# Convolution pieces dealt over five head pairs, the layer norm two pairs from the end, and the mix's loads issued earlier

## The diff under test

The convolution's pieces are dealt over pairs 0 to 4 instead of 0 to 5. The layer norm starts at unit 16 of pair 5 instead of unit 22 of pair 6, and so ends in pair 6. The projections of pair 6 are dealt over the first 14 units of pair 5, and those of pair 7 over pair 6 from its ninth unit or so on, behind the sums of the layer norm, which hold two banks. The `ycs` load keeps its place at the end of the layer norm, now in pair 6; the first mix weights are loaded once the last projection of values is done, at the end of pair 6. Pair 7 carries attention alone. The amount of arithmetic is unchanged.

```diff
-CONV_PAIRS = 6
-LN_AT = 22
+CONV_PAIRS = 5
+LN_PAIR = 5
+LN_AT = 16
...
-        span = UNITS_A_PAIR if fc + 1 < NP - 1 or fc < 0 else LN_AT - 3
+        span = LN_AT - 2 if fc == LN_PAIR else UNITS_A_PAIR
+        skip = upto[LN_AT + 36 - UNITS_A_PAIR] if fc == LN_PAIR + 1 else 0.0
...
-                unit = -1 if fc < 0 else UNITS_A_PAIR * fc + unit_of((sofar + p / 2) / cost * upto[span - 1])
+                unit = -1 if fc < 0 else UNITS_A_PAIR * fc + unit_of(skip + (sofar + p / 2) / cost * (upto[span - 1] - skip))
...
-    for t in range(2):
-        events.append(dict(kind="st", c=0, g=t, pos=pos, nb=2, n=len(events), unit=UNITS_A_PAIR * (NP - 2) + LN_AT + 17 * t + 16, parts=0))
-        pos += 2
+        if fc == LN_PAIR:
+            for t in range(2):
+                events.append(dict(kind="st", c=0, g=t, pos=pos, nb=2, n=len(events), unit=UNITS_A_PAIR * fc + LN_AT + 17 * t + 16, parts=0))
+                pos += 2
...
+            if kind == "v" and c == NP - 1 and g == 4:
+                pool.wait_ge(s_fp, en + 1)
+                for b in range(2):
+                    pool_mix_weights(pool, b)
...
-        LN0 = UNITS_A_PAIR * (NP - 2) + LN_AT
+        LN0 = UNITS_A_PAIR * LN_PAIR + LN_AT
...
-                    pe.matmul(ring(e["pos"]), negblock[:], ycb[c % 2][:], start=c == 0, stop=c == NHT - 1)
+                    mm = pe.matmul(ring(e["pos"]), negblock[:], ycb[c % 2][:], start=c == 0, stop=c == NHT - 1)
+                    if c == NHT - 1:
+                        mm.then_inc(s_fp, 1)
...
                     if i + 4 == 2 * NHT:
-                        pool_mix_weights(pool, 0)
                         pool.wait_ge(s_yo, 64 * 8)
                         for kc in range(KC):
                             pool.dma_start(out=ycs[:, kc, :], in_=ycs_d[:, kc, :]).then_inc(s_ycl, 16)
-                        pool_mix_weights(pool, 1)
```

## What the kernel has to compute

```python
D_MODEL, SEQ, N_META, CONV_WIDTH, N_HEADS, HEAD_DIM, D_FF = 1024, 2048, 16, 31, 16, 64, 2816

u = rms_norm(h, pre_mix_g[l])                 # h: 16 meta tokens, then x: 2064 rows
p = u @ w_in[l]                               # GLU (2048), q, k, v (3 x 1024), gates (2048)
...
def conformer_conv(u_glu, dw_w, dw_b, ln_g, ln_b, w_out):
    a, gate = jnp.split(u_glu, 2, axis=-1)
    u = a * jax.nn.sigmoid(gate)
    y = depthwise_conv(u, dw_w) + dw_b        # 31 taps, causal
    y = jax.nn.silu(layer_norm(y, ln_g, ln_b))
    return y @ w_out

def stick_breaking_block(q_blk, k_pre, v_pre, q_start):
    z = q k^T / 8                             # strictly causal mask
    sp = jnp.where(mask, jax.nn.softplus(z), 0.0)
    r = lax.cumsum(sp, axis=3, reverse=True)
    a = jnp.exp(jnp.where(mask, z - r, -jnp.inf))
    return a @ v

mix = (g_conv * y_conv + g_attn * (y_attn @ w_attn_out[l])) @ w_o[l]
h = h + rms_norm(mix, post_mix_g[l])
u = rms_norm(h, pre_ffn_g[l])
a, b = jnp.split(u @ w_ffn_in[l], 2, axis=-1)
h = h + rms_norm((jax.nn.silu(a) * b) @ w_ffn_out[l], post_ffn_g[l])
```

## The kernel as it stood

| | before |
|---|---|
| median of 3 runs | 1926.46 us (1923.97 to 1933.58) |
| the profiled execution | 1926.42 us, span of its slowest core 1924.9 us |
| spans of the 8 cores | 1901.0 to 1924.9 us |
| PE, DVE, ACT busy over the span | 79%, 61%, 52% |
| granted TensorE clock by core | 0.871 to 0.883 |

### Profiler output for the unedited kernel

The page is one execution under the profiler, slowest core; times in us unless marked ns, Lnnn a source line. Parts: engine busy times, 40 slices in busy tenths (PEclk is TensorE's granted clock), DMA queues, the critical chain, the costliest instruction groups (busy, mean ns, idle before and its releaser), DMA issues.

```text
span 1924.9 us, 31413 instructions; the slowest of 8 cores (1901.0 to 1924.9 us)
## 1 busy us (share of the span) xinstructions
PE 1512.6 (79%) x9926; PEld 679.9 (35%) x10056; DVE 1176.7 (61%) x1500; ACT 1003.0 (52%) x1541; POOL 232.3 (12%) x331
## 2 busy tenths in 40 slices
PE   3898788778888788855332269999599999999998
PEld 2434234233333333431110024444244444444443
DVE  3498699898998989987779733333333223242222
ACT  5676567676766667777787611111344234253211
POOL 3101011101010110011232301110011000000000
PEclk9777789898988899975555579999799999999999
DMA  8887969677879587677777874423668163343231
GB/s 175 102 111 126 99 112 119 106 123 110 121 108 123 94 116 117 113 156 147 156 157 129 180 103 44 44 23 66 208 178 238 71 235 132 129 178 111 108 110 44
DMA packets 425744, 236.79 MB, mean 123 GB/s; under 512 B 375520, under 2 KB 400224, under 8 KB 417904
## 3 DMA queue, kind: packets, MB, share of 16 engines
q0 software_dynamic: 121840, 134.76, 34.1%
q1 hardware_dynamic: 303744, 100.02, 29.3%
HBM read 179.53 MB, written 34.60 MB: 111 GB/s over the span
## 4 chain that ended last, share of the span: by engine, by line
PE 45%; DVE 19%; issue 11%; DMA 10%; ACT 7%; SPq 6%; DVEq 1%; POOL 1%; ACTq 0%; POOLq 0%
PE pp L1196 15%; DVE left L887 15%; PE pp L1012 11%; PE pp L1208 8%; DMA attT<-att 5%; SPq L938 4%; PE pp L533 3%; DMA ls<-yc_d 2%; DVE att L908 2%; SPq L927 2%; PE pp L1170 2%; ACT nt L807 1%; PE pp L784 1%; DMA wsl<-wffin_bf 1%; ACT tk L810 1%
## 5 line engine op out<-in xcount | busy, mean ns | idle before, releaser
L887 DVE TENSOR_TENSOR_SCAN left<-nt,left 128x513 bf16<-128x513 f32 x384 | 478.6, 1288 | 4.9 <-ACT nt L807 4.5
L810 ACT ACTIVATE tk<-pp 128x1024 bf16<-128x1024 f32 (+2 forms) x320 | 287.8, 900 | 207.0 <-DVE att L908 205.5
L807 ACT ACTIVATE nt<-pp 128x1024 f32<-128x1024 f32 (+2 forms) x320 | 289.2, 904 | 63.2 <-PE pp L756 35.3
L1196 PE MATMUL pp<-u2T,wsl 128*128 128x512 bf16 x1378 | 308.8, 381 | 13.4 <-DVE hT L1318 6.5
L752 PE MATMUL pp<-kp,qp 64*128 64x512 bf16 (+3 forms) x640 | 132.6, 408 | 146.8 <-ACT tk L810 129.0
L908 DVE TENSOR_TENSOR att<-tk,left 128x1024 bf16<-128x1024 bf16 (+2 forms) x320 | 202.8, 634 | 67.2 <-DMA attT<-att 67.0
L887 DVE TENSOR_TENSOR_SCAN left<-nt 128x129 bf16<-128x129 f32 (+3 forms) x256 | 197.2, 813 | 35.5 <-ACT nt L807 35.3
L1196 PEld LDWEIGHTS pp<-u2T,wsl 128*128 128x128 bf16 x1408 | 137.0, 98 | 180.3 <-issue 20.6
L1318 DVE TENSOR_TENSOR hT<-pp,sl 128x512 bf16<-128x512 f32 x88 | 60.2, 690 | 226.1 <-PE pp L1196 218.5
L533 PE MATMUL pp<-uT,wsl 128*128 128x512 bf16 (+1 forms) x615 | 144.4, 368 | 16.2 <-ACT yst L568 6.8
L1208 PE MATMUL pp<-wfo,hT 128*128 128x512 bf16 x690 | 151.8, 379 | 5.7 <-DVE hT L1318 5.0
(11 more groups left out here) (116 smaller groups left out, 1673.0 us busy)
## 6 DMA issues: line engine op xcount, KB each, us to landing
wsl<-wffin_bf POOLq DMA_DIRECT2D x44, 1024.0 KB, 5.6
wsl<-wo_bf POOLq DMA_DIRECT2D x16, 1024.0 KB, 6.3
wffin_bf<-w_ffn_in POOLq DMA_DIRECT2D x22, 512.0 KB, 7.8
xt<-x SPq DMA_DIRECT2D x16, 512.0 KB, 5.7
yc_d<-yst POOLq DMA_DIRECT2D x32, 256.0 KB, 3.3
ls<-yc_d POOLq DMA_DIRECT2D x32, 256.0 KB, 3.6
la<-yc_d POOLq DMA_DIRECT2D x32, 256.0 KB, 6.1
h<-x SPq DMA_DIRECT2D x16, 512.0 KB, 6.6
```

The source lines that it names most:

```text
L807: act.activation(out=nt[k % 3][:, :, 512 - w:512], in_=z[:, :, 512 - w:512], func=AF.Sigmoid, scale=-0.125).then_inc(s_nt, 2)
L810: act.activation(out=tk[k % 3][:, :, 512 - w:512], in_=z[:, :, 512 - w:512], func=AF.Sigmoid, scale=0.125).then_inc(s_tk, 1)
L887: dve.tensor_tensor_scan(out=left[:, par, i, hh, 513 - w:514][:, ::-1], data0=nt[k % 3][:, hh, 512 - w:513][:, ::-1], data1=nt[k % 3][:, h ...
L1196: mm = pe.matmul(bank(2 * r + k), w[:, kc, 256 * k + fi * 128:256 * k + (fi + 1) * 128], u2T[g % 2][:, kc, :], start=kc == 0, stop=kc == K ...
```

## Timing with the edit

The edit saved 0.95% of the run time.

| | before | after |
|---|---|---|
| median of 6 runs | 1930.57 us | 1913.31 us |
| ratio after to before | | 0.9905, 95% interval 0.988 to 0.993 |
| the profiled execution | 1926.42 us | 1908.13 us |
| mean span of the 8 cores in it | 1914.5 us | 1898.3 us |

The change made the kernel 0.95% faster, some 18 us. Two of the six runs after (2021.27 and 2028.21 us) fell in a slower state that one die of the chip shows now and then whatever the kernel, and the ratio leaves them out; the other four took 1908.13 to 1914.45 us.

What follows compares the result with a forecast made beforehand. VectorE was taken to bound the time where the change acts, so only stalls could be gained. +20 +32 +33 -80 = +5 us, less a few us of steadier clock, gave +1: 1927 us, range 1895 to 1956.

Steps and rivals of the forecast that it cites:

- +20 us for pairs 0 to 4: Pairs 0 to 4: a fifth more convolution adds some 9 us of TensorE work a pair; half shows, +4 us each.
- The rival that the prediction named: Pairs 0 to 4 turn TensorE-bound and show all 9 us each, +45 instead of +20: 1952 us; no chance of its own.
- A few us of steadier clock: Denser pairs: a steadier clock takes a few us off the +5 us sum, leaving +1.
- +32, +33 and -80 us: Pair 5 with the norm's start 142 us, pair 6 with its end 167 us, pair 7 as bare attention 110 us.
- the collision of the mix's loads with the last transposes: Last 31 us of attention: loads collide with transposes, one wait 14.9 us; this tail should go, counted in pair 7's 80.

## Afterwards

### Why the prediction was wrong

**The outcome.** The forecast was no change (+1 us); the kernel became 0.95% faster (ratio 0.988 to 0.993), attention 17.6 us shorter by the mean of the cores. The median after, 1913.31 us, lies within the range given; the direction was missed.

**The main cause.** In pairs 0 to 5 VectorE and what feeds it set the pace, and TensorE had room. A fifth more convolution in pairs 0 to 4 therefore cost nothing in sum: 607.9 us before, 606.3 after, and 600.9 to 603.7 in four other kernels with the same dealing. Single pairs moved both ways, as VectorE's work in them did: on core 3 pair 0 went from 125.9 to 128.9 us with VectorE busy 114.2 and then 117.2, pair 4 from 125.0 to 117.4 us with VectorE busy 113.9 and then 110.9. What pair 5 lost by giving up its share was real, 111.5 to 105.4 us. With the convolution alone dealt anew, the kernel took 0.993 of its time (0.990 to 0.996): most of the gain. That TensorE doesn't set the pace of pairs 0 to 4 in the changed kernel was shown by leaving out half of the tap matmuls: TensorE was busy 476 instead of 525 us, and these pairs took 603.1 instead of 606.3 us. That VectorE sets it is read from its busy time, 563 of 611 us before; on core 3 each of pairs 0 to 5 before and 0 to 4 after was 6 to 12 us longer than what VectorE was busy in it. No run gave VectorE less to do, and none gave the DMA engines more room, whose busy share was 0.81 in these pairs and whose transposes VectorE waited for most.

**The step that failed.** The prediction read that VectorE is the fuller engine (112 of 120 us busy, TensorE 95) and still expected half of the added TensorE work, 9 us a pair, to lengthen the pairs: +20 us for pairs 0 to 4. They changed by -1.6 us. The term was too large in both its factors: on core 3 TensorE's busy time in the five pairs grew by 11.2 us, not 45, and none of that showed. Two readings of the trace before stood against the term. On core 3 pairs 2 and 3, with a sixth of the convolution each, took 115 and 118 us at a granted clock of 0.90 and 0.91, and VectorE alone was busy 108 and 112 of them:

```profile
330.52:445.78 115.26, 91.70 (x854) 40.17 (x854) 108.06 (x140) 80.17 (x116) 11.10 (x12) 0.90 0.73 110
445.78:564.11 118.33, 96.87 (x872) 42.24 (x872) 112.03 (x142) 80.98 (x118) 19.70 (x18) 0.91 0.79 116
```

And the list of what VectorE waits for in pairs 0 to 4 has 35.3 us for DMA transposes, 15.0 for ScalarE and 2.3 for TensorE, before the change:

```profile
DVE att L908 <- DMA attT<-att: 35.3, 14, 5.6
DVE left L887 <- ACT nt L807: 15.0, 5, 10.8
DVE leftm L872 <- DVE carry L868: 3.3, 19, 0.2
DVE ubf L581 <- PE pp L533: 2.3, 3, 0.8
```

Here the work added to an engine that this list hardly names was free while that engine had room. The room was not endless: with a quarter of the convolution in each of pairs 0 to 3 they took 500.5 us instead of 489.7. TensorE was then busy 450 of 503 us, as much as VectorE, and VectorE's waits for it in these four pairs rose from 1.6 to 7.0 us; those for transposes rose too, from 27.5 to 33.8 us, so the cost need not be TensorE's alone. The rival that the prediction named, that these pairs become bound by TensorE and cost 9 us each, didn't come at a fifth, and at a quarter the cost was 2.7 to 4 us a pair.

The Trainium skill, "Perfetto Trace Analysis", section "Identifying the Most-Contended Engine", says that the engine with the highest occupancy is the one to optimize first, and warns that the busy share of matmuls is a poor measure of how far TensorE is from its peak. The runs agree with both: VectorE was the fullest engine of pairs 0 to 4, and 48 us less work for TensorE gave nothing there; and TensorE, called busy 513 of 611 us, took 447 more matmuls in the same time and showed only 11.2 us more, though part of that is the clock that rose.

**The clock.** "A few us of steadier clock" was right in sign: the granted clock of pairs 0 to 4 rose from 0.87 to 0.94 of the higher level, 2.4 GHz, with the added matmuls in them. In pair 0 of core 3 it rose from 0.78 to 0.96, and TensorE was busy 107.9 us with 992 matmuls after 114.1 us with 867; four of the eight cores were at 0.78 to 0.79 there before the change, the others at 0.92 to 0.94. The rise helped to keep the added work small on TensorE, and the outcome may hang on it: at the busy time that a matmul of pairs 0 to 4 took before, 4995 of them would come to 564 us (an estimate, 513.4 x 4995 / 4548), as full as VectorE. No run has the denser dealing at the lower clock. And in pair 0 the low clock went with more time: before the change the four cores at the low clock took 121.8 to 127.0 us for it, the others 119.3 to 123.1.

**Pairs 5 to 7.** Forecast +32, +33 and -80 us, measured +38.5, +25.7 and -80.2; the sum forecast was -15, measured -16.0. The sum was right by luck: the misses of pairs 5 and 6, +6.5 and -7.3 us, cancel, and the reason was partly wrong. The prediction took the collision of the mix's loads with the last transposes as gone with the move. The collision moves along: with the loads put back to the end of pair 7 that pair took 10.7 us more and pair 6 8.4 us less, and the kernel took 0.9893 of the time before, no worse than with the loads early. A transpose took 7.6 us beside the loads and 3.1 us ahead of them, and pairs 5 to 7 differ by 3.5 us between the two places.

**How the 16 us of pairs 5 to 7 divide.** 8.2 us come with the convolution (6.1 in pair 5 itself). 4.2 come from the start of the layer norm at unit 16 of a pair rather than 22, and 3.5 from the early loads. That the layer norm lies a pair earlier gives 0.1. These parts are from single executions and from pair lengths averaged over cores; the timings (intervals of 0.3% either way) can't tell 4 us, and three executions with the changed pairs 5 to 7 agree within 1.3 us, so the 0.1 is nothing and the 3.5 is clear of the scatter, but not by much. They don't simply add either: with a start at unit 22 of pair 5 and the loads early, pairs 5 to 7 took 427.3 us, no less than with the convolution alone dealt anew. Why unit 16 is better than 22 stays open.

### What to carry to other kernels

Before charging work that moves onto a second-busiest engine, list what the busiest engine waits for in that stretch. Here the second engine was hardly named, and the work was free with a fifth of the convolution in each pair; the first cost came at a quarter, when both engines were equally full. Taking the same work out of the pair that gave it up pays only down to the busiest engine's own time (105 us, 100 of them busy). A transfer that disturbs others wasn't cured by an earlier place: it took most of its toll there too.

### What the runs showed of the hardware

- A DMA transpose of SyncE's queue took 3.1 us to landing (median) in a bare pair and 7.6 us beside 6 MB of loads from GpSimd's queue; the loads of 512 KB took 17.5 us each there.
- From 80 to 685 us the eight cores had a granted clock of 0.87 to 0.91 before the change and 0.94 to 0.95 after it, with some 450 matmuls more. With 951 of the 4995 matmuls left out they had 0.90 to 0.92, no lower than before the change, though there were 500 matmuls fewer than then: their number alone doesn't decide it. What does was not tested.
